# One layer of a hybrid decoder: an earlier output-gate sigmoid, norms taken behind the recurrence, the last modulation groups spread into compression and block scores, block weights loaded ahead

## The edit

- **Output gate.** ACT's Exp moves from behind unit 10 to behind unit 8, DVE's block from behind unit 11 to behind unit 9.
- **Norms.** ACT takes the squares of q (5 jobs), of the prompt's recurrence output (4) and of `ks` (1) as soon as the recurrence is over, DVE sums them ahead of the sample's recurrence, one root serves all ten. Three late jobs (`kw`, the sample's keys, the sample's recurrence output) follow with a second root. q is normalised ahead of unit 27's copy. `hb_free`, for which POOL's attention biases wait, comes from behind `gla_over`.
- **Modulation groups.** Group 9 moves behind the compression's products, its flip to the wait ahead of the block scores; groups 10 and 11 stand in row tiles 0 and 2 of the block scores, their flips in tiles 1 and 3. ACT copies their rows instead of DVE.
- **Transposes.** `kc`, `vc` are turned ahead of q, `ks`, `kw` behind the compression. The compression waits for two `kT` and four `qT` only.
- **Loads.** Block weights go ahead of group 9; the second part of the constants goes ahead of group 10, which lands in `feat` instead of `ring`.
- **Block weights on DVE**: the mask is multiplied for row tile 0 only.

```diff
...
-PLACE = [0, 1, 2, 3, 0, 1, 0, 1, 4, 0, 0, 1, 1, 0, 0, 0, 1, 0]
...
-    return bank[(4 if m < 4 else 2) + m % 2]
+    return bank[(4 if m < 4 else 2 if m < 10 else 6) + m % 2]
...
+    if p == 5:
+        return feat[:, :, :].rearrange("p a b -> p (a b)")
...
             sp.wait_ge(unit_out, 23)
+        if item == ("a", 9):
+            sp.wait_ge(*KC2_DONE)
+            load_block_weights()
+        if item == ("a", 10):
+            sp.wait_ge(st_gla, 32)
+            sp.dma_start(cs[:, EC:CW], cst[:, EC:CW]).then_inc(ld_consts, 16)
...
-    sp.wait_ge(*DONE[-2])
-    for kv, name, ld in ((1, "w_cv", ld_wv), (0, "w_ck", ld_wk)):
-        halves = A[name][0].rearrange("(h j) d e -> h d j e", h=2)
-        for g in range(G):
-            for h in range(2):
-                sp.dma_start(wp[kv][g * DH:(g + 1) * DH, :, h * DH:(h + 1) * DH], halves[h]).then_inc(ld, 16)
...
-    sp.wait_ge(st_gla, 32)
-    sp.dma_start(cs[:, EC:CW], cst[:, EC:CW]).then_inc(ld_consts, 16)
...
-    for m in range(9, 12):
-        ada_flip(m - 1)
-        ada_group(m)
-    ada_flip(11)
...
-    pe.wait_ge(gla_over, 1)
...
+    pe.wait_ge(mod_ok, 8)
+    for j, (c, b) in enumerate(((Z_KC, 1), (Z_VC, 3))):
+        for t in range(QT):
+            last = flip(bank[b][:, t * P:(t + 1) * P], z[:, t, c:c + P])
+        last.then_inc(k_t, 1)
+    ada_flip(8)
+    pe.wait_ge(gla_over, 1)
...
-    pe.wait_ge(kv_ok, 1)
-    for j, c in enumerate((Z_KC, Z_VC, Z_KS, Z_KW)):
-        pe.wait_ge(qT_ok, j + 1)
-        for t in range(QT):
-            last = flip(bank[4 + j][:, t * P:(t + 1) * P], z[:, t, c:c + P])
-        last.then_inc(k_t, 1)
...
-    pe.wait_ge(kT_ok, 5)
-    pe.wait_ge(ld_consts, 32)
-    pe.wait_ge(qT_ok, R + 1)
-    pe.wait_ge(mod_ok, 12)
...
+    pe.wait_ge(kT_ok, 2)
+    pe.wait_ge(qT_ok, R)
     for kv, ld, b in ((1, ld_wv, 6), (0, ld_wk, 4)):
         pe.wait_ge(ld, 64)
...
                  lambda part, j: kT[part, kv, j:j + CST * 31 + 1:CST]).then_inc(cmp_pe, 1)
+    pe.wait_ge(kv_ok, 1)
+    pe.wait_ge(mod_ok, 9)
+    for c, b in ((Z_KS, 1), (Z_KW, 2)):
+        for t in range(QT):
+            last = flip(bank[b][:, t * P:(t + 1) * P], z[:, t, c:c + P])
+        last.then_inc(k_t, 1)
+    pe.wait_ge(qT_ok, R + 1)
+    for j, c in enumerate((Z_KS, Z_KW)):
+        last = flip(bank[0][:, j * NS:(j + 1) * NS], z[0:NS, QT, c:c + P], NS)
+    last.then_inc(k_t, 1)
+    ada_group(9)
+    pe.wait_ge(ld_consts, 32)
...
+    ada_flip(9)
     pe.wait_ge(cmp_dve, 6)
+    pe.wait_ge(kT_ok, 5)
+    pe.wait_ge(mod_ok, 10)
...
+        if t % 2 == 0:
+            ada_group(10 + t // 2)
+        else:
+            ada_flip(10 + t // 2)
...
+    pe.wait_ge(mod_ok, 12)
...
-        if n == 10:
-            a.wait_ge(unit_act, 6)
+        if n == 8:
+            a.wait_ge(unit_act, 5)
...
             for p in range(2):
                 last = a.activation(silu[p], gr[:, 2 * p:2 * p + 2, :], ACT.Exp, scale=-1.0)
             last.then_inc(mx_act, 1)
+        if n == 10:
             weights_high(1)
...
+        if job >= 2:
+            a.wait_ge(qss_ok, job - 1)
...
+    a.wait_ge(unit_dve, 9)
+    a.wait_ge(o_ok, 2 * QT)
+    for t in range(TILES):
+        squares(t, z[0:ROWS[t], t, Z_Q:Z_KC])
+    for t in range(QT):
+        squares(TILES + t, z[:, t, 0:512])
+    a.wait_ge(unit_dve, 11)
+    squares(TILES + QT, z[:, 0:QT, Z_KS:Z_KS + P])
+    a.wait_ge(qss_ok, TILES + QT + 1)
...
+    steps.link(a.activation(sq[:, :, 0:10], sq[:, :, 0:10], ACT.Ln, bias=eps, scale=1.0 / DH))
...
+    a.activation(sq[:, :, 0:10], sq[:, :, 0:10], ACT.Exp, scale=-0.5).then_inc(qrs_ok, 1)
     unit_out_of_bank(EARLY + 14)
...
-    for t in range(TILES):
-        m = ROWS[t]
-        if t >= 2:
-            a.wait_ge(qss_ok, t - 1)
-        a.activation(sqj[t % 2][0:m, 0:512], z[0:m, t, Z_Q:Z_KC], ACT.Square)
-        for j, c in enumerate((Z_KS, Z_KW)):
-            last = a.activation(sqj[t % 2][0:m, 512 + j * P:512 + (j + 1) * P], z[0:m, t, c:c + P], ACT.Square)
-        last.then_inc(qsq_ok, 1)
...
-    root(sq[:, :, :], sq[:, :, :], 1.0 / DH).then_inc(qrs_ok, 1)
+    LATE_JOBS = TILES + QT + 1
+    squares(LATE_JOBS, z[:, 0:QT, Z_KW:Z_KW + P])
+    squares(LATE_JOBS + 1, z[0:NS, QT, Z_KS:Z_KW + P].rearrange("p (a b) -> p a b", b=P)[:, 0:3:2, :])
+    a.wait_ge(sg_ok, 4)
+    squares(LATE_JOBS + 2, z[0:NS, QT, 0:512])
+    a.wait_ge(qss_ok, LATE_JOBS + 3)
+    steps.mark(a.activation(gss[0:NS, QT, 0:H], gss[0:NS, QT, 0:H], ACT.Ln, bias=eps[0:NS], scale=1.0 / DV))
+    steps.mark(a.activation(knew[:, 0:QT, 0:G], knew[:, 0:QT, 0:G], ACT.Ln, bias=eps, scale=1.0 / DH))
+    steps.link(a.activation(knew[0:NS, QT, :], knew[0:NS, QT, :], ACT.Ln, bias=eps[0:NS], scale=1.0 / DH))
+    a.activation(gss[0:NS, QT, 0:H], gss[0:NS, QT, 0:H], ACT.Exp, scale=-0.5).then_inc(mx_act, TILES + 1)
+    a.activation(knew[:, 0:QT, 0:G], knew[:, 0:QT, 0:G], ACT.Exp, scale=-0.5)
+    a.activation(knew[0:NS, QT, :], knew[0:NS, QT, :], ACT.Exp, scale=-0.5).then_inc(qrs_ok, 1)
     a.activation(gates[:, 0:QT, :], z[:, 0:QT, Z_NG:ZW], ACT.Exp, scale=-1.0)
...
-    for t in range(TILES):
-        m = ROWS[t]
-        if t >= 2:
-            a.wait_ge(gs_ok, t - 1)
-        elif t == 0:
-            a.wait_ge(gla_over, 1)
-            a.wait_ge(ada_t, 12)
-        a.activation(gsj[t % 2][0:m], z[0:m, t, 0:512], ACT.Square).then_inc(mx_act, 1)
-    a.wait_ge(gs_ok, TILES)
-    root(gss[:, :, 0:H], gss[:, :, 0:H], 1.0 / DV).then_inc(mx_act, 1)
...
+    def ada_row_out(m):
+        a.wait_ge(ada_out, m + 1)
+        a.activation(ada_rows(m), ada_bank(m)[:, :], ACT.Copy).then_inc(ada_row, 1)
+    ada_row_out(9)
...
+        if t % 2:
+            ada_row_out(10 + t // 2)
...
-        if n == 11:
+        if n == 9:
             v.wait_ge(samp_out, 2)
...
+    def square_sums(job, out_, rows_, *shape):
+        v.wait_ge(qsq_ok, job + 1)
...
+        v.tensor_reduce(out_, src, AX.X, ALU.add).then_inc(qss_ok, 1)
+    for t in range(TILES):
+        square_sums(t, sq[0:ROWS[t], t, 0:8], ROWS[t], G * R, DH)
+    for t in range(QT):
+        square_sums(TILES + t, gss[:, t, 0:H], P, H, DV)
+    square_sums(TILES + QT, sq[:, 0:QT, 8:10], P, QT, G, DH)
...
+    v.wait_ge(qrs_ok, 1)
+    for t in range(TILES):
+        m = ROWS[t]
+        src = z[0:m, t, Z_Q:Z_KC].rearrange("p (g r d) -> p g r d", g=G, r=R)
+        dst = qn[t][0:m].rearrange("p (r g d) -> p g r d", g=G, r=R)
+        rs = sq[0:m, t, 0:8].rearrange("p (g r) -> p g r", g=G)
+        v.tensor_tensor(dst, src, spread(rs, DH), ALU.mult).then_inc(qn_ok, 1)
...
-    for t in range(TILES):
-        m = ROWS[t]
-        v.wait_ge(qsq_ok, t + 1)
-        v.tensor_reduce(sq[0:m, t, :], sqj[t % 2][0:m, :].rearrange("p (h d) -> p h d", d=DH), AX.X,
-                        ALU.add).then_inc(qss_ok, 1)
+    v.memset(nss[:, 0:1], 0.0).then_inc(hb_free, 1)
+    LATE_JOBS = TILES + QT + 1
+    square_sums(LATE_JOBS, knew[:, 0:QT, 0:G], P, QT, G, DH)
+    square_sums(LATE_JOBS + 1, knew[0:NS, QT, :], NS, 2 * G, DH)
+    square_sums(LATE_JOBS + 2, gss[0:NS, QT, 0:H], NS, H, DV)
+    for j, b in enumerate((1, 3)):
+        v.wait_ge(k_t, j + 1)
+        v.tensor_copy(kT[:, j, 0:SEQ], bank[b][:, :]).then_inc(kT_ok, 1)
+    v.wait_ge(qrs_ok, 2)
+    v.wait_ge(ld_small, 80)
+    prompt = [z[:, 0:QT, c:c + P].rearrange("p t (g d) -> p t g d", g=G) for c in (Z_KS, Z_KW)]
+    sample = [z[0:NS, QT, c:c + P].rearrange("p (g d) -> p g d", g=G) for c in (Z_KS, Z_KW)]
+    for j in range(2):
+        steps.mark(v.tensor_tensor(prompt[j], prompt[j], spread((sq[:, 0:QT, 8:10], knew[:, 0:QT, 0:G])[j], DH), ALU.mult))
+        steps.mark(v.tensor_tensor(sample[j], sample[j], spread(knew[0:NS, QT, :][:, 2 * j:2 * j + 2], DH), ALU.mult))
+    steps.settle()
+    for j in range(2):
+        for t in range(QT):
+            v.tensor_tensor(prompt[j][:, t], prompt[j][:, t], among(kgain[:, j, :], G), ALU.mult)
+        last = v.tensor_tensor(sample[j], sample[j], among(kgain[0:NS, j, :], G), ALU.mult)
+    last.then_inc(kv_ok, 1)
...
-    ada_row_out(9)
-    v.wait_ge(qrs_ok, 1)
...
-    mod_group(9)
-    ada_row_out(10)
-    for t in range(TILES):
...
-            steps.mark(v.tensor_tensor(k, k, spread(sq[0:m, t, 8 + 2 * j:10 + 2 * j], DH), ALU.mult))
...
-            last = v.tensor_tensor(k, k, among(kgain[0:m, j, :], G), ALU.mult)
-    last.then_inc(kv_ok, 1)
-    mod_group(10)
-    ada_row_out(11)
-    mod_group(11)
...
-    for j in range(4):
+    for j, b in ((2, 1), (3, 2)):
         v.wait_ge(k_t, j + 1)
-        v.tensor_copy(kT[:, j, 0:SEQ], bank[4 + j][:, :]).then_inc(kT_ok, 1)
+        v.tensor_copy(kT[:, j, 0:SEQ], bank[b][:, :]).then_inc(kT_ok, 1)
...
-    for t in range(TILES):
-        m = ROWS[t]
-        v.wait_ge(mx_act, 2 + t)
-        v.tensor_reduce(gss[0:m, t, 0:H], gsj[t % 2][0:m].rearrange("p (h d) -> p h d", d=DV), AX.X,
-                        ALU.add).then_inc(gs_ok, 1)
...
```

(38 more changed lines are left out.)

38 lines of the change are left out of this document (13 added, 25 removed).

## What the kernel has to compute

```python
mod = silu(c) @ w_ada + b_ada                        # 6 x 1024 columns; sh1,sc1,g1 and sh2,sc2,g2
h = rms(x, norm1) * (1 + sc1) + sh1
gq,gk,gv,ga,gr,nq,kc,vc,ks,vs,kw,vw,ng = split(h @ w_in)
o_g = gla(gq, gk, gv, log_sigmoid(ga @ w_gla_a + b) / 16)   # recurrence over 512 rows
o_g = rms(o_g, gla_norm) * silu(gr)                  # output gate: gr * sigmoid(gr)
qn, ksn, kwn = rms(nq, q_norm), rms(ks, ks_norm), rms(kw, kw_norm)
kc, vc = rms(compress(kc, w_ck)), compress(vc, w_cv) # blocks of 32 rows, stride 16
o_n = gates . (block attention, selected attention, window attention)
x = x + g1 * (concat(o_g, rms(o_n)) @ w_out)
x = x + g2 * convffn(rms(x, norm2) * (1 + sc2) + sh2)
```

## The kernel as it stood

| | before |
|---|---|
| median of three runs | 1044.39 us |
| the profiled execution | 1047.96 us, of which the span is 1046.3 us |
| PE busy | 946.0 us (90%) |
| DVE, ACT, POOL busy | 353.9, 356.0, 309.8 us |
| TensorE clock, mean of the span | 0.921 of full speed |

### Its profile

The page is one execution under the profiler, slowest core; times in us unless marked ns, Lnnn a source line. Parts: engine busy times, 40 slices in busy tenths (PEclk is TensorE's granted clock), DMA queues, the critical chain, the costliest instruction groups (busy, mean ns, idle before and its releaser), DMA issues.

```text
span 1046.3 us, 16872 instructions
## 1 busy us (share of the span) xinstructions
PE 946.0 (90%) x6771; PEld 778.3 (74%) x6771; DVE 353.9 (34%) x849; ACT 356.0 (34%) x740; POOL 309.8 (30%) x235
## 2 busy tenths in 40 slices
PE   2899949989988699979797988999999999999998
PEld 1544636777847544456566988999999999999997
DVE  2200272524256468843424115322222222310001
ACT  3103024612033157744614235333333333312120
POOL 0003030312320900007053464444344343523431
PEclk9799977998765569999997998999999999999999
DMA  9922520402177700039573231323323323334330
GB/s 324 329 101 80 201 80 28 168 10 87 75 281 171 193 1 1 2 103 282 160 205 84 61 101 50 92 81 90 93 81 89 93 81 89 83 98 109 104 96 22
DMA packets 129295, 117.28 MB, mean 112 GB/s; under 512 B 13870, under 2 KB 107755, under 8 KB 128987
## 3 DMA queue, kind: packets, MB, share of 16 engines
q1 hardware_dynamic: 124496, 100.64, 31.6%
q0 software_dynamic: 4720, 15.55, 4.8%
HBM read 110.88 MB, written 9.45 MB: 115 GB/s over the span
## 4 chain that ended last, share of the span: by engine, by line
PE 82%; DVE 5%; DMA 4%; issue 3%; ACT 3%; POOL 1%; SPq 1%; DVEq 0%; POOLq 0%
PE bank L1459 14%; PE bank L1460 14%; PE bank L1461 14%; PE bank L861 6%; PE bank L959 6%; PE bank L1187 4%; PE bank L950 3%; PE bank L936 3%; PE bank L943 3%; DMA z<-in_w_ada_dram 2%; PE bank L902 2%; PE bank L1244 2%; PE bank L1274 2%; DMA ring<-in_w_ada_dram 2%; PE bank L1075 1%
## 5 line engine op out<-in xcount | busy, mean ns | idle before, releaser
L1460 PE MATMUL bank<-feat_r,ring_r 128*128 128x272 f32 x672 | 193.7, 288 | 0.0
L1459 PE MATMUL bank<-qk_r,ring_r 128*128 128x272 f32 x672 | 193.5, 288 | 0.0
L1461 PE MATMUL bank<-qk_r,ring_r 128*128 128x272 f32 x672 | 193.2, 288 | 0.0
L830 POOL TENSOR_TENSOR ring_r<-ring,ring_r 128x1024 fp32r<-128x1024 f32 x44 | 108.9, 2477 | 146.9 <-ACT ring_r L1872 146.9
L1461 PEld LDWEIGHTS bank<-qk_r,ring_r 128*128 128x128 f32 x672 | 126.5, 188 | 0.0
L1459 PEld LDWEIGHTS bank<-qk_r,ring_r 128*128 128x128 f32 x672 | 126.3, 188 | 0.0
L1460 PEld LDWEIGHTS bank<-feat_r,ring_r 128*128 128x128 f32 x672 | 126.0, 187 | 0.0
L807 POOL DMA_DIRECT2D z<-in_cache_kv_dram x64 | 34.2, 536 | 149.6 <-PE bank L861 108.4
L1872 ACT ACTIVATE ring_r<-ring 128x1024 fp32r<-128x1024 f32 x44 | 46.1, 1053 | 88.7 <-DMA ring<-in_w_gate_dram 85.3
L861 PE MATMUL bank<-cs,room 128*128 128x128 f32 (+3 forms) x293 | 48.1, 308 | 27.4 <-DMA room<-in_nsa_norm_dram 11.8
L861 PEld LDWEIGHTS bank<-cs,room 128*128 128x128 f32 (+3 forms) x293 | 37.2, 159 | 34.2 <-issue 15.1
(11 more groups left out here) (432 smaller groups left out, 2017.3 us busy)
## 6 DMA issues: line engine op xcount, KB each, us to landing
ring<-in_w_ada_dram SPq DMA_DIRECT2D x10, 2048.0 KB, 8.3
ring<-in_w_up_dram SPq DMA_DIRECT2D x22, 512.0 KB, 3.8
ring<-in_w_gate_dram SPq DMA_DIRECT2D x22, 512.0 KB, 3.8
ring<-in_w_in_dram SPq DMA_DIRECT2D x3, 2048.0 KB, 7.8
room<-in_cache_kv_dram SPq DMA_DIRECT2D x32, 192.0 KB, 3.0
ring<-in_cache_kv_dram SPq DMA_DIRECT2D x32, 192.0 KB, 3.7
z<-in_w_ada_dram SPq DMA_DIRECT2D x2, 2048.0 KB, 20.2
z<-in_cache_kv_dram POOLq DMA_DIRECT2D x64, 64.0 KB, 4.3
```

The source lines that it names most:

```text
L830: pool.tensor_tensor(rounded(low), low, high_part(high), ALU.subtract).then_inc(u_split, 1)
L1459: pe.matmul(dst, rounded(high), rounded(x_high), start=first, stop=False)
L1460: pe.matmul(dst, rounded(high), rounded(x_low), start=False, stop=False)
L1461: return pe.matmul(dst, rounded(low), rounded(x_high), start=False, stop=last)
```

## Forecast, written ahead of the run

PE, busy 90% of the span, was taken as the bound, so only removing its waits or lifting its clock helps. 13.6 + 12.5 = 26.1 us gives 1021.9 or 1018.3; 1020 was taken, own range 1009 to 1029, 8 in 10 within 1008 to 1033.

## Measured

New time over old: 0.973, so faster.

| | before | after |
|---|---|---|
| median of the runs | 1045.52 us (4 runs, 1038.85 to 1047.99) | 1015.94 us (4 runs, 1011.12 to 1019.56) |
| the profiled execution | 1047.96 us, span 1046.3 | 1019.56 us, span 1017.9 |
| PE busy | 946.0 us (90%) | 935.5 us (92%) |
| TensorE clock, mean of the span | 0.921 | 0.941 |

The changed kernel takes 0.973 of the time before, with a 95% interval of 0.969 to 0.977. The gain is 24 to 30 us; 26.1 was forecast.

The account below looks back on a forecast made before the run.

Parts of the forecast that it names:

- The start of the gate: Output gate: ACT's Exp can start at 120.1 us instead of 131.94, once the sample's columns are turned.
- The end of the gate: Output gate: block ends at 140.9 us, PE starts the forget gate at 141.7 instead of 152.84; stop 2.3 us, not 13.44.
- The clock after the gate: Forget gate: some 2 us of it at full clock, the rest as before; 2.5 us gained, bounds 0 and 7.4.
- Part A: Output gate moved earlier: 13.6 us gained, bounds 11.1 and 18.5.
- Part B: From the sample's recurrence to the first attention scores: 12.5 us gained, bounds 7.5 and 17.
- The new wait: Before the compression: PE waits 2.5 us for ACT's copies of q.
- The block scores: Block scores: PE becomes the bound and the stage takes 21.4 us; DVE's floor is 16.6.
- rival 1: Clock stays up after the gate's short stop and in the block scores: 33.5 us gained, 1011 us; chance 0.12.
- The loads: SP's chain of block weights, group 9, constants and group 10: all land before PE needs them, cost 0.
- Rival 4: Load chain on SP stalls PE, the slower case: gain gone if the chain takes 70 us, twice as long; chance 0.04.
- The table loads: Late root: by the skill's drain rule its two loads cost 2.8 us more, gain 23.3 instead of 26.1.
- Rival 3: Recurrence: gate's gain given back at a transfer or POOL's splits, only 3 us of A left, 1032 us; chance 0.06.

Follow-up runs that it names:

- POOL was held back: Changed kernel, but POOL starts its second group of splits only after DVE copied unit 11, behind the gate's multiply: 0.970 of the kernel before, 1014.0 us.
- PE no longer waited for the gate: Changed kernel, but ACT instead of DVE copies units 11 and 13: 0.974 of the kernel before, 1016.4 us.
- the first trace: Profiled execution of the changed kernel in its first set of runs: 1019.56 us; that set's median 1015.94 us, 0.973 of the kernel before.
- the second: Trace of the same changed kernel, unaltered, in a second set of runs: median 1018.4 us, 0.977 of the kernel before.
- the runs without the gate: Changed kernel with the output gate's sigmoid back in its old place: 0.986 of the kernel before, 1031.4 us.
- the gate alone: Kernel before with only the output gate moved: 0.990 of the kernel before, 1036.6 us.
- the kernel with the third split early: Changed kernel with ACT copying units 11, 13 and q ahead of the late root, plus ACT rounding the third split weights earlier: 0.963 of the kernel before, 1007.3 us.

## Afterwards

### Why the prediction was right, and where its steps were off

**The start of the gate: right.** Exp starts 2.9 us ahead of 120.1, in a trace in which unit 13 too ends 2.9 us early.

**The end of the gate: a term missed, 2.8 us.** The step "the block then ends at 120.1 + 20.8" took the duration of the multiply from the earlier trace rows, where POOL had finished its splits before. Moved forward, it fell beside them: 1.43 us each instead of 0.72. So the stop was 5.07 and not 2.3 us, until POOL was held back (2.20), or until PE no longer waited for the gate (0.72, the multiply still at 5.72). The text bounded the moved steps by what waits for them, and did not ask what runs beside them. The reciprocal stood beside the same splits in both kernels and took 13.77 us in both. The Trainium skill (SBUF — State Buffer, Who interferes with whom) says that VectorE and GpSimd are in each other's way when the VectorE instruction has two inputs in SBUF and GpSimd reads SBUF. The runs agree: the multiply has two, the reciprocal one. The Trainium skill, in the same section, calls the ports that the two engines share an exclusive lock. Here both slowed: the multiplies to twice their time, and POOL's eight operations from 9.3 to 11.4 us, the last three of them from 3.18 to 4.64. In the trace a multiply and a subtraction end in turn, one pair each 1.53 us. Whether one of them stands still while the other runs is not shown.

**The clock after the gate: right for the stop that was forecast, and not for the one that came.** 2.5 us were taken. It is 1.1 with the stop of 5.07 (stretch 1 gives 9.4, the stop 8.37 of it), the other part of what A lacks, 2.2 with 2.20 and 3.9 with 0.72. That the forget gate does not bring the clock back held in every trace. That a short stop would still let it fall inside the forget gate held too, even at 0.72.

**Part A, 13.6: measured 9.4**, and 13.5 with POOL held back.

**Part B, 12.5: 14.4 in the first trace, 18.9 in the second, 13.2 by the runs without the gate.** The early sums lie in DVE's idle time as written: `gla_over` ends 1.34 us behind PE's last product (1.3 forecast). The new wait is where it was put, PE for ACT's copies of q. Its 5.1 us are twice the 2.5, but PE had gained as much before: q's transposes ran at full clock (2.31 us). With them at the lower level for the most part (3.63 us) the wait was 2.2 us, and with them wholly at it (4.22) it was 1.6. The time from the last product to the compression is set by ACT, 9.1 us, forecast 10.1. Compression 13.87 (13.8), the wait for DVE's copies 0.78 (0.7), to the block scores 10.5 (11.1).

**The block scores: 21.2 us where 21.4 were forecast, and 17.0 where the clock rose.** The text named 16.6 as the floor that DVE sets. Nine traces have this stage unaltered: two took 21.2 us, one 18.8 and six 16.9 to 17.3. That is what rival 1 said of the block scores; of the forget gate and the compression it was wrong.

**The loads: right.** No modulation group waits, and the block weights are there. That nothing binds there is true by little: the constants bound the gate alone (7.37 us), and `w_ck` the kernel with the third split early (2.21 us). Rival 4's "little more than half the rate" is seven tenths by the earlier trace rows (213 against 304 GB/s).

**The table loads.** The two loads of the late root stand at 288.76 and 290.81 with 1.28 us each; Ln and Exp start 0.02 and 0.01 us after their ends, and ACT's work ahead of each load ends less than 0.1 us before it. The drain of some 1.38 us, which the Trainium skill (ScalarE: Activation LUTs, What ACT_TABLE_LOAD costs) adds to the load at every switch of tables, is not seen here either; with it the compression would have begun 2.8 us later, at 297.9 and not 295.16.

**The sum.** 26.1 forecast, 29.6 and 26.2 by two sets of runs. A was 4.2 too high, B some 2 too low at the lower level and 6 at the higher; that the errors cancelled, and the total came within a few us of 26.1, is luck. The start of the program, 2.9 us, and the rest, 1.7, came on top in the first trace and belong to no edit. Two slips of the text change nothing in it: 300.4 and the three small steps make 302.4 and not 302.6, and the rivals' times start partly from the median (rival 1) and partly from the profiled execution (rivals 2 and 3), which are 3.6 us apart.

**The rivals.** Rival 1, the clock staying up, came about in part, in the block scores alone. Rival 3, a gain given back at POOL's splits or a transfer, was seen in one case, the gate alone (2.3 us at the constants). Its place at POOL's third split is real but old: 3.03 us before, 1.43 in the changed kernel, where the modulation group ahead of it ran partly at the lower level (3.07 us instead of 1.92), and 3.0 again in the kernels with a shorter stop at the gate. The two rows of the changed kernel:

```profile
191.04 3.07 PE L911 MATMUL bank<-ring,cT 128*32 128x512 f32 x16
199.93 2.12 PE L945 MATMUL bank<-room_r,qk_r 128*128 128x512 f32 x8 [1.43 <-POOL room_r L747]
```

Rivals 2, 4 and 5 did not come about.
